# The mixture's gather in fp32, the router on the turned x1, and two units of the second expert loaded in the projection

### What is the reference?

```python
mod = silu(c) @ w_ada + b_ada
sh1, sc1, gt1, sh2, sc2, gt2 = split(mod, 6)
h = rmsnorm(x, g_pre_mix) * (1 + sc1) + sh1
z = h @ w_in
...
o = concatenate([latent_attention, chunk_attention], axis=-1) @ w_o
x = x + gt1 * rmsnorm(o, g_post_mix)
h = rmsnorm(x, g_pre_ffn) * (1 + sc2) + sh2
logits = h @ w_router + b_router
top_val, top_idx = top_k(logits, 4)
gates = softmax(top_val)
# for each token and each of its four experts e:
gu = h @ w_gu[e] + b_gu[e]
gate, up = minimum(gu[:, :F], 7), clip(gu[:, F:], -7, 7)
y = ((up + 1) * gate * sigmoid(1.702 * gate)) @ w_down[e] + b_down[e]
f = sum of gates * y
x = x + gt2 * rmsnorm(f, g_post_ffn)
```

### What does the change do?

- Gather: one fp32 operand hs (x1 times the scale row, by GpSimd) in place of three bf16 parts; the selection matrix carries 1/rms of the token; the shift is added when the gathered rows leave PSUM, on VectorE instead of ScalarE. The first gather is in two halves around the table's matmuls.
- Router: TensorE turns x1 itself. w_router is multiplied by the scale ahead of it, the shift times w_router goes into the bias, and 1/rms is applied to the logits.
- Attention: the probabilities are divided by their sum on GpSimd before they are turned; the product with V has V as stationary operand and comes out turned; four groups ahead instead of three, six buffers (PB = 6) instead of three plus three.
- Projection: x1 is formed in halves of 512 columns; the first token tile's x1 is turned between the two halves of the second tile's projection.
- Loads: units 1 and 2 of expert 1 are issued when the last attention output is turned; unit 0 of expert 1 when x1 and hs are done. h2, h2T and the rows of the shift leave the ring's places.
- End: the last half of the last w_down unit has a semaphore of its own; fewer keep_clock matmuls; the residual is formed in another order.

```diff
-        s_sb = take([P, 3, 512], start=base_w)
-        p_sb = take([P, 3, 512], start=base_w + 1536)
-        pT = take([P, 2, 512], start=base_w + 3072)
...
+        p_sb = take([P, PB, 512], start=base_w)
...
-        h2 = take([P, TH, D], start=UNIT)
-        h2T = take([P, KC, SEQ], start=UNIT + TH * D)
...
-        hb = take([P, TH, 3, D], BF16)
+        hs = take([P, TH, D])
...
+        scr = take([P, TH, D], start=base_gm)
+        x1T = [take([P, KC, P]), take([P, KC, P], start=base_actT)]
...
-            sp.wait_ge(S["wo_ps"], 2)
+            sp.wait_ge(S["oT_sb"], 4)
+            load(sp, 1, 1, 1)
+            load(sp, 1, 1, 2)
+            sp.wait_ge(S["wo_ps"], 2 * TH)
             load(sp, 0, 0, 2)
             load(sp, 0, 0, 3)
-            sp.wait_ge(S["h2_ok"], 2 * TH)
+            sp.wait_ge(S["x1_ok"], 2 * TH)
+            sp.wait_ge(S["hs_ok"], TH)
             load(sp, 1, 1, 0)
-            load(sp, 1, 1, 2)
-            sp.wait_ge(S["lg_ps"], 1)
-            sp.wait_ge(S["hb_ok"], 3 * TH)
-            load(sp, 1, 1, 1)
...
+            for i, (mixer, b, heads) in enumerate(GROUPS):
+                K, n = (b + 1) * P, len(heads)
+                p3 = p_sb[:, i % PB, :].rearrange("p (n k) -> p n k", n=n)
+                pool.wait_ge(S["inv_ok"], i + 1)
+                nc.gpsimd.tensor_tensor(p3, p3, sums_of(i).unsqueeze(2).to_broadcast([P, n, K]),
+                                        ALU.mult).then_inc(S["p_ok"], 1)
...
+            for t in range(TH):
+                pool.wait_ge(S["x1_ok"], 2 * t + 2)
+                nc.gpsimd.tensor_tensor(hs[:, t, :], xs[:, t, :], bc[SC2], ALU.mult).then_inc(S["hs_ok"], 1)
...
-                        last = mm(ps[:, 4 + part % 2, h * VD:(h + 1) * VD], pT[:, i % 2, j * P:(j + 1) * P],
-                                  vals[:, kb, h * VD:(h + 1) * VD], start=(kb == 0), stop=(kb == b))
+                        last = mm(ps[64 * (h % 2):64 * (h % 2) + 64, 4 + part % 2, (h // 2) * P:(h // 2 + 1) * P],
+                                  vals[:, kb, h * VD:(h + 1) * VD], pT[:, i % 2, j * P:(j + 1) * P],
+                                  start=(kb == 0), stop=(kb == b))
...
-            project(0, 0, range(KC // 2))
-            pe.wait_ge(S["o_ok"], 4)
-            outputs_turned(2)
-            outputs_turned(3)
-            project(0, 1, range(KC // 2))
-            pe.wait_ge(S["oT_dve"], 2)
-            project(0, 0, range(KC // 2, KC))
-            project(0, 1, range(KC // 2, KC)).then_inc(S["wo_ps"], 1)
+            project(0, 0, range(KC)).then_inc(S["wo_ps"], 1)
+            pe.wait_ge(S["oT_sb"], 4)
+            project(0, 1, range(KC)).then_inc(S["wo_ps"], 1)
             pe.wait_ge(S["mod_ok"], 6)
...
+            last.then_inc(S["col2_ps"], 1)
+            project(1, 0, range(KC)).then_inc(S["wo_ps"], 1)
+
+            def x1_turned(t):
+
+                for b in range(2):
+                    pe.wait_ge(S["x1_ok"], 2 * t + b + 1)
+                    transposes([(xs[:, t, (4 * b + i) * P:(4 * b + i + 1) * P], P) for i in range(4)],
+                               ps[:, 4 + 2 * t + b, :]).then_inc(S["x1T_ps"], 1)
+
+            x1_turned(0)
             project(1, 1, range(KC)).then_inc(S["wo_ps"], 1)
 
...
+            def logits(t):
+
                 for k in range(KC):
                     if k % 4 == 0:
-                        pe.wait_ge(S["h2T_sb"], 2 * t + k // 4 + 1)
-                    last = mm(ps[:, 0, t * E:(t + 1) * E], h2T[:, k, t * P:(t + 1) * P], wr[:, k, :],
-                              start=(k == 0), stop=(k == KC - 1))
-            last.then_inc(S["lg_ps"], 1)
+                        pe.wait_ge(S["x1T_sb"], 2 * t + k // 4 + 1)
+                    last = mm(ps[:, 0, t * E:(t + 1) * E], x1T[t][:, k, :], wr_sc[:, k, :], start=(k == 0), stop=(k == KC - 1))
+                return last
+
+            logits(0)
+            x1_turned(1)
+            logits(1).then_inc(S["lg_ps"], 1)
...
-                    n = 0
                     for t in range(TH):
-                        for i in range(3):
-                            last = mm(ps[:, GATE, k * SLOT:(k + 1) * SLOT], hb[:, t, i, k * P:(k + 1) * P],
-                                      sel[:, t, :], start=(n == 0), stop=(n == 5))
-                            n += 1
+                        last = mm(ps[:, GATE, k * SLOT:(k + 1) * SLOT], hs[:, t, k * P:(k + 1) * P], sel[:, t, :],
+                                  start=(t == 0), stop=(t == TH - 1))
                 if k == KC - 1:
...
-            gather(range(KC))
+            gather(range(KC // 2))
...
-            keep_clock(2, 3)
+            gather(range(KC // 2, KC))
+            keep_clock(1, 3)
...
-                    if ends:
-                        keep_clock(1 + d, TR)
+                    if ends and d == 0:
+                        keep_clock(1, TR)
...
-            keep_clock(1, TR)
...
-            def h2_turned(t):
-                for b in range(2):
-                    act.wait_ge(S["h2T_ps"], 2 * t + b + 1)
-                    nc.scalar.copy(h2T[:, 4 * b:4 * b + 4, t * P:(t + 1) * P],
-                                   ps[:, 4 + 2 * t + b, :].rearrange("p (k s) -> p k s", k=4)).then_inc(S["h2T_sb"], 1)
-
-            def part(t, i):
-
-                if i:
-                    act.wait_ge(S["hb_sub"], 2 * t + i)
-                nc.scalar.copy(hb[:, t, i, :], h2[:, t, :]).then_inc(S["hb_ok"], 1)
-
-            h2_turned(0)
-            part(0, 1)
-            act.wait_ge(S["h2_ok"], 4)
-            part(1, 0)
-            part(0, 2)
-            h2_turned(1)
-            part(1, 1)
+                o_near, o_far, x_near, x_far = (ssq[:, 4 * t + i:4 * t + i + 1] for i in range(4))
+                act.wait_ge(S["wo_ps"], 2 * t + 1)
...
-                act.wait_ge(S["gath_ps"], job + 2)
-                nc.scalar.copy(xgT, ps[:, 4, :]).then_inc(S["xg_ok"], 1)
...
+                for n in range(2):
+                    on = slice(n * 512, n * 512 + 512)
+                    link(v.scalar_tensor_tensor(scr[:, t, on], ps[:, 4 + 2 * t + n, :], rstd[:, t:t + 1], bc[GT1][:, on],
+                                                ALU.mult, ALU.mult))
+                    v.tensor_tensor(xs[:, t, on], xs[:, t, on], scr[:, t, on], ALU.add).then_inc(S["x1_ok"], 1)
...
+            v.tensor_tensor(wr_sc, wr, cols[:, 0:KC].unsqueeze(2).to_broadcast([P, KC, E]), ALU.mult).then_inc(
+                S["wr_sc_ok"], 1)
...
+            for t in range(TH):
+                last = v.scalar_tensor_tensor(lg[:, t, :], ps[:, 0, t * E:(t + 1) * E], rstd[:, 2 + t:3 + t], brt,
+                                              ALU.mult, ALU.add)
...
-                    last = v.tensor_scalar(sel[:, t, :], slots, posm[:, t, bass.ds(ex, 1)], None, ALU.is_equal)
+                    last = v.tensor_scalar(sel[:, t, :], slots, posm[:, t, bass.ds(ex, 1)], rstd[:, 2 + t:3 + t],
+                                           ALU.is_equal, ALU.mult)
...
+            def shift_rows(job):
+
+                dve.wait_ge(S["gath_ps"], job + 1)
+                v.tensor_tensor(xgT.rearrange("p (k s) -> p k s", k=KC), ps[:, 4, :].rearrange("p (k s) -> p k s", k=KC),
+                                cols[:, KC:2 * KC].unsqueeze(2).to_broadcast([P, KC, SLOT]), ALU.add).then_inc(
+                                    S["xg_ok"], 1)
...
+                shift_rows(job + 1)
```

More of the change, by code:

```diff
@@ L57 @@
 SC_BANK = [0, 1, 6]
+PB = 6
 GROUPS = []
@@ L186, in build @@
         act_b = take([P, 512])
+        base_actT = at[0]
         actT = take([P, 512])
         y_sb = take([P, 512])
[L189 removed]
+        sel = take([P, TH, SLOT])
         selG = take([P, TH, 2, SLOT])
@@ L224, in build, with nmax, sums_of @@
         ssq, rms, rstd = small[:, 44:52], small[:, 52:60], small[:, 60:68]
-        nmax = small[:, 68:80]
         rsum = small[:, 80:112]
-        rrec = small[:, 112:120]
         nb_neg = small[:, 120:122]
         gsum = small[:, 122:124]
+        def nmax(i, n):
+            at_n = (68, 72, 76, 112, 116, 124)[i % PB]
+            return small[:, at_n:at_n + n]
+        def sums_of(i):
+            mixer, b, heads = GROUPS[i]
+            first = (2 * mixer + b) * HEADS + heads[0]
+            return rsum[:, first:first + heads[-1] - heads[0] + 1:heads[1] - heads[0]]
         ones = small[:, 128:129]
         spare = small[:, 132:133]
+        part_sum = small[:, 64:68]
         ps = ctx.enter_context(nc.psum_tensor("ps", [P, 8, 512], F32))
@@ L256, in build @@
         rows_dram = nc.dram_tensor("rows", [len(SPREAD), D], F32).ap()
+        rows_of = {v: rows_dram[i] for i, v in enumerate(SPREAD)}
         x_v = x[0].rearrange("(t p) d -> p t d", p=P)
@@ L300, in load, with load_halves @@
             sp.dma_start(weights(m, u), src.rearrange("a p k n -> p (a k) n")).then_inc(arrived[place(m, u)], 16)
+        def load_halves(sp, e, m):
+            src = dn_v[e:e + 1, :, KC // 2:, :].rearrange("a p k n -> p (a k) n")
```

(107 more changed lines are left out.)

158 lines of the change are left out of this document (76 added, 82 removed).

### What does the profiler show before the change?

The page is one execution under the profiler, slowest core; times in us unless marked ns, Lnnn a source line. Parts: engine busy times, 40 slices in busy tenths (PEclk is TensorE's granted clock), DMA queues, the critical chain, the costliest instruction groups (busy, mean ns, idle before and its releaser), DMA issues.

```text
span 1182.2 us, 17674 instructions
## 1 busy us (share of the span) xinstructions
PE 967.1 (82%) x7002; PEld 397.7 (34%) x7003; DVE 259.0 (22%) x551; ACT 188.8 (16%) x338; POOL 42.7 (4%) x33
## 2 busy tenths in 40 slices
PE   4897998999998666666799987667778699889976
PEld 2574755433333121112233332112222233323322
DVE  1167534312111111111112111111111112112113
ACT  1102524111211111111112111111111111211112
POOL 1070012000000000000000000000000000000000
PEclk9998998799999898887999997888989999989998
DMA  9989557799999999999999999999999993999994
GB/s 349 349 301 363 209 221 291 288 416 367 419 418 418 418 418 418 418 418 418 418 419 418 418 418 417 417 418 417 419 418 417 417 417 124 419 418 419 418 416 198
DMA packets 83955, 448.51 MB, mean 379 GB/s; under 512 B 4340, under 2 KB 6460, under 8 KB 51068
## 3 DMA queue, kind: packets, MB, share of 16 engines
q1 hardware_dynamic: 82684, 445.77, 93.2%
q0 software_dynamic: 832, 2.39, 0.6%
q10 hardware_dynamic: 416, 0.00, 0.0%
HBM read 447.09 MB, written 1.06 MB: 379 GB/s over the span
## 4 chain that ended last, share of the span: by engine, by line
SPq 45%; PE 35%; DMA 11%; DVE 4%; issue 3%; ACT 1%; POOL 0%; DVEq 0%; ACTq 0%; POOLq 0%
SPq L300 43%; DMA mem<-in_w_gu_dram 9%; PE ps L795 8%; PE ps L817 4%; PE ps L773 4%; PE ps L507 2%; PE ps L608 2%; PE ps L813 2%; DMA mem<-in_w_in_dram 2%; PE ps L452 1%; PE ps L520 1%; PE ps L741 1%; PE ps L499 1%; PE ps L636 1%; PE ps L659 1%
## 5 line engine op out<-in xcount | busy, mean ns | idle before, releaser
L773 PE MATMUL ps<-mem 128*32 128x512 f32 x1472 | 212.4, 718 | 104.8 <-DMA mem<-in_w_gu_dram 104.8
L795 PE MATMUL ps<-mem 128*64 128x512 f32 x896 | 201.0, 602 | 23.6 <-DMA mem<-in_w_gu_dram 23.6
L773 PEld LDWEIGHTS ps<-mem 128*32 128x32 f32 x1472 | 45.5, 121 | 247.8 <-DMA mem<-in_w_gu_dram 159.0
L795 PEld LDWEIGHTS ps<-mem 128*64 128x64 f32 x896 | 64.7, 138 | 152.7 <-issue 112.5
L1299 DVE TENSOR_SCALAR mem<-ps 64x512 f32<-64x512 f32 x23 | 15.7, 683 | 453.2 <-PE ps L773 453.2
L1011 ACT ACTIVATE mem<-mem 128x512 f32<-128x512 f32 x37 | 23.3, 630 | 511.7 <-DVE mem L1299 315.0
L817 PE MATMUL ps<-mem 128*64 128x512 f32 x448 | 99.2, 595 | 4.3 <-DVE mem L1313 4.3
L813 PE MATMUL ps<-mem 128*32 128x512 f32 x736 | 86.4, 601 | 14.3 <-DVE mem L1313 9.3
L741 PE MATMUL ps<-mem 64*128 64x512 f32 x296 | 78.0, 647 | 0.0
L1304 DVE TENSOR_SCALAR mem<-ps 128x512 f32<-128x512 f32 x14 | 9.7, 692 | 282.0 <-PE ps L795 282.0
L685 PE MATMUL ps<-mem 128*128 128x64 bf16 x1824 | 67.9, 196 | 0.0
(11 more groups left out here) (208 smaller groups left out, 673.6 us busy)
## 6 DMA issues: line engine op xcount, KB each, us to landing
mem<-in_w_gu_dram SPq DMA_DIRECT2D x128, 2048.0 KB, 25.6
mem<-in_w_down_dram SPq DMA_DIRECT2D x64, 2048.0 KB, 30.6
mem<-in_w_ada_dram SPq DMA_DIRECT2D x11, 2048.0 KB, 16.7
mem<-in_w_in_dram SPq DMA_DIRECT2D x3, 2048.0 KB, 19.1
mem<-in_w_o_dram SPq DMA_DIRECT2D x1, 4096.0 KB, 22.5
mem<-in_w_ada_dram SPq DMA_DIRECT2D x2, 1024.0 KB, 18.7
mem<-rows POOLq DMA_DIRECT2D x4, 512.0 KB, 5.7
mem<-in_w_in_dram SPq DMA_DIRECT2D x1, 1664.0 KB, 20.0
```

The source lines that it names most:

```text
L773: last = mm(ps[FEW * g:FEW * g + FEW, GATE, :], xgT[:, kk * SLOT:kk * SLOT + FEW], weights(m, u)[:, k, 512 * g:512 * g + 512], start=False ...
L795: last = mm(ps[SLOT * g:SLOT * g + SLOT, GATE + bank, :], xgT[:, kk * SLOT:(kk + 1) * SLOT], weights(m, u)[:, k, bank * F + 512 * g:bank * ...
```

### What were the times without the change?

| | us |
|---|---|
| time, median of 3 | 1184.16 |
| profiled execution | 1184.16 |
| its span | 1182.2 |
| busy: TensorE matmul | 967.1 |
| busy: TensorE weight load | 397.7 |
| busy: VectorE | 259.0 |
| busy: ScalarE | 188.8 |
| busy: GpSimd | 42.7 |
| moved by DMA: 448.51 MB, mean | 379 GB/s |

### What happened to the run time?

Slower: a run takes 1.7% more time than it did.

| kernel | median us | runs | ratio to before, 95% interval |
|---|---|---|---|
| before | 1184.06 | 4 | |
| after | 1203.53 (1200.82 to 1206.89) | 4 | 1.0171 [1.0142, 1.0200] |

The account below looks back on a forecast made before the run. Mostly bound by the expert-weight stream at 417 to 419 GB/s, so only its standstills count. 1184.2 - 11.5 (front) + 6.3 + 4.2 (gathers) - 1.5 (tail) = 1181.7 us, range 1175.5 to 1187.5.

Parts of the forecast that it names:

- the front: Stretch from projection to the first job's matmuls: a shorter router chain starts the first job some 11.5 us earlier.
- the three-job expert: The expert in the 124 GB/s slice of the weight stream: two longer gathers there cost 4.2 us more.
- The fp32 gather: In the expert loop: a job costs about 2.1 us more, counted only at full rings, 6.3 and 4.2 us.
- a full ring: All nine units of the weight buffer filled, so the expert-weight stream stands still; only there do longer gathers cost time.
- the fourth job's first release: Fourth job frees its first weight unit, at 282.9 before; three gathers behind the start make it 6.3 us later.
- the forecast's five: The gathers counted as costing time: three before the fourth job's first release, 6.3 us, two in the three-job expert, 4.2 us.
- a way to lose here: Rival: router chain loses only 6 us, TensorE at lower clock, gathers cost 10.5 us: about 1187; slower overall 0.20.
- The early units: Expert 1's two early units fill idle DMA time in the projection, so all of the 11.5 us reaches the stream.
- The tail: End of the kernel: last gathers longer, fillers fewer, norm shorter; 1.5 us less.

### Why was the prediction wrong?

**The main cause is code loading.** The forecast, 1181.7 us, counted only what the instructions do. It had no term for where they stand. TensorE's expert loop stayed loaded in the kernel before; in the kernel after it was fetched anew on every round: the instruction queue moved 92 packets of 256 instructions against 19 (68 against none between 300 and 1065 us), and TensorE stood idle up to 9.9 us at the return to the loop's head. With 48 instructions put in front of it, and nothing else changed, the kernel went from 1203.5 to 1180.8 us, and with 256 in front it stayed at 1202.6. Putting 208 instructions in front of the loop of the kernel before made that one 13.8 us slower. The change did not make the loop longer (1651 instructions against 1747); by taking 46 instructions out ahead of it, it put the loop at another place, and there it does not stay. The Trainium skill, in "Runtime: NRT & Kernel Launch", section "Instruction fetch mechanics", says that TensorE has 128 KiB for instructions, 2048 of them, filled in blocks of 256, and that a taken branch to a block outside the current window of two waits for a DMA. The traces agree with the size of the blocks (16.4 KB a packet) and, where the loop did not stay, with the wait at the branch; they disagree with a window of two, as a loop of 1747 instructions ran its rounds without one packet, and the measurement decides. By that page 2048 instructions are eight blocks; that a loop on seven stays and one on eight does not would fit if one of the eight is always being filled, but no trace here shows that part.

**How much of it reached the end.** TensorE lost 79.9 us to waits for nothing at the heads of jobs against 18.2 before, and only about 16 of the 62 us more arrived. Most returns fell where DMA was the limit and the kernel was not held up by them. Between profiles that all have the low clock ahead of the first job (more on it under the front), the span was 1202.7 us in the kernel after and 1186.1 with the loop moved by 30 idle matmuls, so 16.6 us; in runs it is 13.8 us in the kernel before, and 16 to 23 us in the kernel after, depending on whether the moved kernel's upper or lower group of runs (1188 or 1180 us) is taken. Three ways show, each priced here as an estimate from the rates: the stream fell from 418 to about 416 GB/s over the loop, some 4 us; one slice of 30 us ran at 373 GB/s, some 3 us; and before the three-job expert the stream ran 10 us at 206 GB/s, some 5 us. That last half rate stands in all three profiles whose loop is fetched anew and in none of the others; what halves it is not shown, and the three were not separated by a run.

**The fp32 gather, 10.5 us forecast: 12 to 15 us with clocks compared alike, 8.9 us by the medians.** The step was that half a gather goes from 0.86 to 1.90 us, that this stands in TensorE's chain, and that it only counts for five gathers ahead of a full ring: three ahead of the fourth job's first release (6.3 us) and two in the three-job expert (4.2 us). The mechanism held. From the first job's start to that release it was 66.3 us in the kernel before and 72.1 with the fp32 gather and its loop loaded, so 5.8 us more; the stream's slices around the three-job expert fell from 417 and 124 GB/s to 409 and 72, which is an estimated 4.3 us. A full job's period shows 27.38 us with fp32 and 25.73 us with the bf16 matmuls put back, so 1.65 us a gather at full clock and not 2.1: behind the second, bf16 half VectorE's copy was what ended last. That the sum still came out is because gathers that fell in the low clock cost more, 3.5 us a half. Not in the forecast's five was the first gather, ahead of the first job: at the low clock its two fp32 halves took 7.2 us and the bf16 ones 2.9. With the bf16 matmuls put back the kernel took 1171.96 us instead of 1180.81; but seven of ten runs of the one had the high clock and three of four of the other the low one. Profiles that both have the low clock differ by 15.4 us (1186.1 and 1170.7), runs with the high clock by 12 (one run on the bf16 side).

**The front, 11.5 us forecast: 4.9 us in the kernel after.** The step was that the router on the turned x1 leaves 7 us from the projection's end to the logits where 16.9 stood, that the projection ends 1.5 us earlier, and that half a gather ahead of the table saves 0.8 us; these three make 12.2 us, of which 11.5 were put in the sum. It was wrong in size at each. The projection ended 0.9 us earlier (183.0 against 183.9). From there to the logits 10.3 us were left, so 6.6 us were gained and not 9.9. And from the logits to the first job it was 18.4 us against 15.8, so 2.6 us were lost where 0.8 should be gained: each half of the fp32 gather took 3.5 to 3.7 us at a granted clock of 0.50, and the second stands between the job table and the job. The low clock had been named as a way to lose here, but it is no new thing of the change: the kernel before has it in its profile over the same 200 to 212 us, where its whole gather took 2.77 us. At full clock, in the profile with the loop moved by 48 instructions, the first job began at 205.0. That is 11.6 us ahead of the kernel before, but only by comparing a high clock with a low one, and so by luck; the kernel before with its own loop moved, whose clock was 1.00 from 206 us, began it at 213.6, so alike it is 8.6 us. Which clock a run gets is not fixed by the kernel: three kernels, among them the one with the loop moved by 48 instructions, have their runs in two groups 7 us apart. Over these thirty runs the mean granted clock is 0.941 to 0.947 in every run of the lower groups (up to 1183.1 us) and 0.931 to 0.940 in every run of the upper ones (from 1187.0 us). That it is the stretch from 200 us that makes the difference is read from three profiles (one of the lower group at full speed there, two of the upper at half), in which the first job began at 205.0, 210.8 and 211.5; nothing was run that sets the clock.

**The early units, said to fill idle time and pass the whole front gain on: no effect of their own.** With both issued after x1 instead of in the projection, the fastest run was 1179.70 us, against 1179.61, and the upper groups lie at 1188 in both. They do end the stream's work earlier, but in the profile with the units late the nine units were already full at 209 us, and the next could only be issued at 213.0. So the DMA time they fill in the projection is idle time that moves to just before the first job: 200 to 212 us at 2 GB/s in the kernel after.

**The tail, 1.5 us forecast: 1.7 us measured.** From the start of the last gate and up matmuls to the end of the span it was 25.7 us before (1156.5 to 1182.2) and 24.0 us after (1178.7 to 1202.7).

**Put together.** The spans of the profiles with the low clock were 1182.2 us before, 1186.1 with the change and its loop loaded, and 1202.7 with the change as made. So of the loss about 16.6 us is code loading and about 4 us the change itself, for which 2.5 us of gain were forecast. That the moved kernel's median, 1180.81 us, lies within a microsecond of the forecast is luck: most of its runs had the high clock, and the 1184.2 us that the forecast started from was a run with the low one.

### What carries over to other kernels?

Look at the instruction queue's packets in every profile of a kernel with a long loop: if they go on inside the loop, its code is loaded again each round, and idle time with no releaser at the loop's head is the sign. The cost comes and goes with a few instructions anywhere ahead of the loop, so it can swallow or fake the effect of any change; before a change is judged, move the loop by part of a block and time it once more. Here the change as made lost 1.7%, and the same change with 48 idle instructions in front was even. Compare profiles and runs of like granted clock as well: two of the medians here differed by 8.9 us where like clocks differed by 12 to 15. And a transfer that is issued earlier gains only if the ring would otherwise not have been full when its first place comes free.

### What was not expected of the hardware?

- A loop of 1651 instructions on TensorE was fetched anew each round (92 and 93 packets in all) at two places and not at two others (18 packets), while one of 1747 stayed at one place (19) and not at another (94).
- A return to the head of such a loop took 4.0 to 10.1 us under a weight stream of 416 GB/s, where it showed in the chain.
- In all three profiles with such a loop the stream ran at about 210 GB/s for some 8 to 10 us before it stood still for the three-job expert; in the profiles with the loop loaded it went from its full rate to nothing without such a stretch.
- Three kernels each fell in two groups of runs 7 us apart, each kernel on one chip, at 1180 and 1188 us, with TensorE's granted clock at 1.00 in one profile and at 0.50 in two others from about 200 us.
- Two fp32 products of 128x64 with 128x128 weights took 0.48 us at full clock (1.90 us for eight), and the six bf16 products that they replace 0.22 us (0.86 us for 24).
